# Final stage of a hybrid decoder block: statistics in two groups, three tiles weighted on GpSimd, last down product in 384 and 128 columns

### Which function is being tuned?

```python
h = h + hybrid_mixer(rms_norm(h, norm_mix_w[l]), ...)
h = h + moe_ffn(rms_norm(h, norm_ffn_w[l]), router_w[l], ...)   # top 4 of 32 experts
return rms_norm(h, norm_final_w)

def rms_norm(x, w):
    return x * lax.rsqrt(jnp.mean(x * x, axis=-1, keepdims=True) + RMS_EPS) * w

def expert_block(xb, e):
    h = xb @ gu_w[e] + gu_b[e]
    x_glu = jnp.minimum(h[:, 0::2], SWIGLU_LIMIT)
    x_lin = jnp.clip(h[:, 1::2], -SWIGLU_LIMIT, SWIGLU_LIMIT)
    act = x_glu * jax.nn.sigmoid(SWIGLU_ALPHA * x_glu) * (x_lin + 1.0)
    return act @ dn_w[e] + dn_b[e]
```

### Which lines change?

The eight tiles' statistics are made in two groups of four, each with its own root. Fewer squares stand between the sigmoids of the last expert. VectorE scales and weights tiles 0 to 3 and 7 in one operation each; GpSimd multiplies tiles 4, 5 and 6 by the norm's weights and ScalarE scales them. The second half of the last down product is made as 384 columns and then 128, with the small product that sums the rest rows' squares between them. The rest rows get their output first and are written first.

```diff
-        ACT_TILES = 3
+        EARLY, POOL_TILES = TT // 2, 3
+        LAST = PW // 2
...
-                for k in range(TT - ACT_TILES):
-                    if k < ACT_TILES:
-                        sp.wait_ge(s_sd, 2 * RT + k + 1)
-                        tile_out(k)
-                    sp.wait_ge(s_o, k + 1)
-                    tile_out(ACT_TILES + k)
+                for t in range(EARLY):
+                    sp.wait_ge(s_o, t + 1)
+                    tile_out(t)
+                for k in range(POOL_TILES):
+                    sp.wait_ge(s_sd, 2 * RT + k + 1)
+                    tile_out(EARLY + k)
+                    if k == 0:
+                        sp.wait_ge(s_o, EARLY + 1)
+                        tile_out(TT - 1)
...
+                pool.wait_ge(s_mi, 7 * 16)
+                for t in range(EARLY, EARLY + POOL_TILES):
+                    pool.wait_ge(s_sq2, TT + t + 1)
+                    nc.gpsimd.tensor_tensor(sum_of(t), sum_of(t), nw3, ALU.mult).then_inc(s_pz, 1)
                 for k in range(2):
                     pool.wait_ge(s_out[k], 16 * TT // 2)
-                pool.wait_ge(s_sd, 2 * RT + ACT_TILES + 1)
-                pool.wait_ge(s_o, TT - ACT_TILES + 1)
+                pool.wait_ge(s_o, EARLY + 2)
+                pool.indirect_dma_start(out_pieces, bass.IndirectOffsetOnAxis(ap=idx_s2[:, 0:1], axis=0), Y2, None,
+                                        bounds_check=PIECES * T - 1, oob_is_err=False).then_inc(s_sc, 16)
+                pool.wait_ge(s_sd, 2 * RT + POOL_TILES + 1)
+                pool.wait_ge(s_o, EARLY + 3)
                 pool.indirect_dma_start(out, bass.IndirectOffsetOnAxis(ap=idx_s[:, 0:1], axis=0), Yt, None,
                                         bounds_check=T - 1, oob_is_err=False).then_inc(s_sc, 16)
-                pool.wait_ge(s_o, TT - ACT_TILES + 2)
-                pool.indirect_dma_start(out_pieces, bass.IndirectOffsetOnAxis(ap=idx_s2[:, 0:1], axis=0), Y2, None,
-                                        bounds_check=PIECES * T - 1, oob_is_err=False).then_inc(s_sc, 16)
...
+                def root(k, w):
+                    act.wait_ge(s_ms2, TT + k)
+                    nc.scalar.activation(w, w, ACT.Sqrt).then_inc(s_rt2, 1)
+
+                def row_squares(k, source, width):
+                    act.wait_ge(s_ye, 5 * n + 5 + k)
+                    act.wait_ge(s_sq2, 2 * TT + k - 1)
+                    column = (2, 0, 1, 3)[k - 1]
+                    nc.scalar.activation(sqj3[:, 0:width], source, ACT.Square, accum_out=rows_sq[:, column:column + 1]
+                                         ).then_inc(s_sq2, 1)
+
+                def scaled(k):
+                    act.wait_ge(s_pz, 1 + k + 1)
+                    nc.scalar.activation(sum_of(EARLY + k), sum_of(EARLY + k), ACT.Copy,
+                                         scale=stat3[:, 2, EARLY + k:EARLY + k + 1]).then_inc(s_sd, 1)
+
+                squares = {KT - 3: (0,), KT - 2: (1, 2), KT - 1: (3,)}
                 for f in range(KT):
                     glu_sigmoid(n, f)
-                    if f >= KT - GROUPS:
-                        for t in range(GROUP * (f - KT + GROUPS), GROUP * (f - KT + GROUPS + 1)):
-                            square_sum(t, 2, TT + t)
-                act.wait_ge(s_ms2, TT + 1)
-                nc.scalar.activation(stat3[:, 1, :], stat3[:, 1, :], ACT.Sqrt).then_inc(s_rt2, 1)
-                act.wait_ge(s_nm, 2 * RT + 1)
-                for t in range(ACT_TILES):
-                    act.wait_ge(s_h, TT + t + 1)
-                    nc.scalar.activation(sum_of(t), sum_of(t), ACT.Copy, scale=stat3[:, 2, t:t + 1]).then_inc(s_sd, 1)
-                act.wait_ge(s_sq2, 2 * TT)
-                act.wait_ge(s_ye, 5 * n + 6)
-                nc.scalar.activation(sqj3[:, 0:HALF], rows[:, 0:HALF], ACT.Square, accum_out=rows_sq[:, 0:1]).then_inc(s_sq2, 1)
-                act.wait_ge(s_ye, 5 * n + 7)
-                act.wait_ge(s_sq2, 2 * TT + 1)
-                nc.scalar.activation(sqj3[:, 0:PW], rows2, ACT.Square, accum_out=rows_sq[:, 2:3]).then_inc(s_sq2, 1)
-                act.wait_ge(s_ye, 5 * n + 8)
-                act.wait_ge(s_sq2, 2 * TT + 2)
-                nc.scalar.activation(sqj3[:, 0:HALF], rows[:, HALF:D], ACT.Square, accum_out=rows_sq[:, 1:2]).then_inc(s_sq2, 1)
-                act.wait_ge(s_ms2, TT + 2)
-                nc.scalar.activation(rows_rt[:, :], rows_rt[:, :], ACT.Sqrt).then_inc(s_rt2, 1)
+                    for t in squares.get(f, ()):
+                        square_sum(t, 2, TT + t)
+                root(1, stat3[:, 1, 0:EARLY])
+                for t in range(EARLY, TT):
+                    square_sum(t, 2, TT + t)
+                root(2, stat3[:, 1, EARLY:TT])
                 act.wait_ge(s_nm, 2 * RT + 2)
-                act.wait_ge(s_h, TT + ACT_TILES + 1)
-                nc.scalar.activation(Yt[:, HALF:D], Yt[:, HALF:D], ACT.Copy, scale=rows_rs[:, 0:1]).then_inc(s_sd, 1)
+                scaled(0)
+                row_squares(1, rows2, PW)
+                scaled(1)
+                scaled(2)
+                row_squares(2, rows[:, 0:HALF], HALF)
+                row_squares(3, rows[:, HALF:D - LAST], HALF - LAST)
+                root(3, rows_rt[:, 1:2])
+                row_squares(4, rows[:, D - LAST:D], LAST)
+                root(4, rows_rt[:, 0:1])
+                act.wait_ge(s_nm, 2 * RT + 4)
+                act.wait_ge(s_h, TT + 1)
+                nc.scalar.activation(Yt[:, 0:HALF], Yt[:, 0:HALF], ACT.Copy, scale=rows_rs[:, 0:1]).then_inc(s_sd, 1)
                 act.sem_inc(s_yr, 3)
...
-                def weighted_tile(t):
-                    dve.wait_ge(s_sq2, TT + t + 1)
-                    nc.vector.tensor_tensor(sum_of(t), sum_of(t), nw3, ALU.mult).then_inc(s_h, 1)
+                def mean_of(dst, sums_of_squares):
+                    nc.vector.tensor_scalar(dst, sums_of_squares, 1.0 / D, RMS_EPS, ALU.mult, ALU.add).then_inc(s_ms2, 1)
+
+                def inverse(k, dst, roots):
+                    dve.wait_ge(s_rt2, TT + k)
+                    nc.vector.reciprocal(dst, roots).then_inc(s_nm, 1)
+
+                def row_part(k, dst, product, g):
+                    dve.wait_ge(s_dn, 5 * n + (2, 1, 3, 4)[k - 1])
+                    nc.vector.scalar_tensor_tensor(out=dst, in0=product, scalar=g, in1=dst, op0=ALU.mult, op1=ALU.add
+                                                   ).then_inc(s_ye, 1)
 
                 for f in range(KT):
                     glu(n, n, f)
-                    if f >= KT - ACT_TILES:
-                        weighted_tile(f - KT + ACT_TILES)
+                dve.wait_ge(s_mi, 7 * 16)
+                dve.wait_ge(s_par, (2 + PIECES) * 16)
+                dve.wait_ge(s_sq2, TT + EARLY)
+                mean_of(stat3[:, 1, 0:EARLY], stat3[:, 0, 0:EARLY])
+                inverse(1, stat3[:, 2, 0:EARLY], stat3[:, 1, 0:EARLY])
+                dve.wait_ge(s_nm, 2 * RT + 1)
+                for t in range(EARLY):
+                    scaled_tile(t)
                 dve.wait_ge(s_sq2, 2 * TT)
-                nc.vector.tensor_scalar(stat3[:, 1, :], stat3[:, 0, :], 1.0 / D, RMS_EPS, ALU.mult, ALU.add
-                                        ).then_inc(s_ms2, 1)
-                dve.wait_ge(s_rt2, TT + 1)
-                nc.vector.reciprocal(stat3[:, 2, :], stat3[:, 1, :]).then_inc(s_nm, 1)
-                dve.wait_ge(s_nm, 2 * RT + 1)
-                for t in range(ACT_TILES, TT):
-                    scaled_tile(t)
-
+                mean_of(stat3[:, 1, EARLY:TT], stat3[:, 0, EARLY:TT])
                 dve.wait_ge(s_ls, 16 * TT * TOPK + 32)
                 dve.wait_ge(s_db, 16 * (PIECES + 1) * (n + 1))
                 dve.wait_ge(s_is, 32 * n + 32)
+                ch.link(nc.vector.scalar_tensor_tensor(out=rows2, in0=dnb2, scalar=gate2, in1=rows2, op0=ALU.mult, op1=ALU.add))
+                inverse(2, stat3[:, 2, EARLY:TT], stat3[:, 1, EARLY:TT])
+                row_part(1, rows2, ps[:, 6, 0:PW], gate2)
+                dve.wait_ge(s_nm, 2 * RT + 2)
+                scaled_tile(TT - 1)
                 ch.link(nc.vector.scalar_tensor_tensor(out=rows, in0=dnb, scalar=gate, in1=rows, op0=ALU.mult, op1=ALU.add))
-                ch.link(nc.vector.scalar_tensor_tensor(out=rows2, in0=dnb2, scalar=gate2, in1=rows2, op0=ALU.mult, op1=ALU.add))
-                dve.wait_ge(s_par, (2 + PIECES) * 16)
                 dve.wait_ge(s_scr, n + 1)
-                dve.wait_ge(s_dn, 5 * n + 1)
-                nc.vector.scalar_tensor_tensor(out=rows[:, 0:HALF], in0=ps[:, 2, :], scalar=gate, in1=rows[:, 0:HALF],
-                                               op0=ALU.mult, op1=ALU.add).then_inc(s_ye, 1)
-                dve.wait_ge(s_ye, 5 * n + 6)
-                nc.vector.tensor_tensor(Yt[:, 0:HALF], rows[:, 0:HALF], nw3[:, 0:HALF], ALU.mult)
-                dve.wait_ge(s_dn, 5 * n + 2)
```

(64 more changed lines are left out.)

### What did one profiled run look like?

One profiled execution on the slowest core, in us unless ns is written; L12 is line 12 of the kernel. 1 busy time (PEld: TensorE's weight loads), 2 busy tenths in 40 slices (PEclk: granted clock), 3 DMA queues, 4 the chain that ended last, 5 costly groups with the idle time before them and its releaser, 6 DMA issues.

```text
span 2220.7 us, 50128 instructions
## 1 busy us (share of the span) xinstructions
PE 2155.5 (97%) x19164; PEld 1567.3 (71%) x19165; DVE 1300.2 (59%) x2543; ACT 646.8 (29%) x1161; POOL 352.1 (16%) x356
## 2 busy tenths in 40 slices
PE   8999998899999899999999999999999999999996
PEld 3444445888445777887788877788778877788775
DVE  7776543455655355666656655566655665556664
ACT  3232001444423222222222322222222332223223
POOL 0000001221013111221121211122112211122121
PEclk9999999999998999999999999999999999999998
DMA  3111112333435777988888988799887999789986
GB/s 146 65 48 48 57 57 65 98 106 108 157 115 193 274 282 277 330 306 312 344 281 315 338 330 297 261 328 335 317 318 277 344 341 337 267 297 346 346 314 258
DMA packets 138798, 534.90 MB, mean 241 GB/s; under 512 B 29587, under 2 KB 63527, under 8 KB 89568
## 3 DMA queue, kind: packets, MB, share of 16 engines
q1 hardware_dynamic: 116848, 489.31, 57.0%
q0 software_dynamic: 21904, 44.98, 9.3%
HBM read 484.58 MB, written 40.05 MB: 236 GB/s over the span
## 4 chain that ended last, share of the span: by engine, by line
PE 94%; DVE 2%; issue 2%; DMA 1%; ACT 0%; POOL 0%; SPq 0%; POOLq 0%; DVEq 0%; ACTq 0%
PE ps L2694 42%; PE ps L2737 17%; PE ps L2231 5%; PE ps L2062 5%; PE ps L2513 3%; PE ps L2146 3%; PE ps L2721 2%; PE ps L2330 2%; PE ps L2772 2%; PE ps L2116 1%; PE ps L2504 1%; PE ps L2339 1%; PE ps L2312 1%; DMA arena<-sum_s 1%; PE ps L2344 1%
## 5 line engine op out<-in xcount | busy, mean ns | idle before, releaser
L2694 PE MATMUL ps<-arena 128*128 128x128 f32 (+3 forms) x8192 | 963.8, 280 | 10.4 <-issue 10.4
L2694 PEld LDWEIGHTS ps<-arena 128*128 128x128 f32 x8192 | 957.4, 191 | 22.6 <-issue 22.6
L2737 PE MATMUL ps<-arena 128*64 128x512 f32 x1984 | 393.3, 543 | 2.5
L1916 DVE TENSOR_TENSOR arena<-arena 128x1024 f32<-128x1024 f32 x248 | 294.3, 1218 | 0.0
L2737 PEld LDWEIGHTS ps<-arena 128*64 128x64 f32 x1984 | 140.4, 137 | 206.1 <-issue 187.1
L1192 ACT ACTIVATE arena<-arena 128x160 f32<-128x160 f32 x256 | 86.1, 336 | 644.0 <-DVE arena L1903 644.0
L1903 DVE TENSOR_SCALAR arena<-ps,arena 128x160 f32<-128x160 f32 x256 | 97.7, 382 | 297.6 <-PE ps L2694 296.7
L846 POOL DMA_INDIRECT sum_s<-arena,idx_s x31 | 51.4, 1660 | 892.1 <-ACT arena L1218 892.1
L1201 ACT COPY arena<-arena 128x1024 f32<-128x1024 f32 x186 | 191.4, 1029 | 0.0
L2231 PE MATMUL ps<-arena 128*128 128x512 f32 x280 | 120.6, 592 | 0.8 <-ACT arena L1020 0.8
L1907 DVE SCALAR_TENSOR_TENSOR arena<-arena 128x160 f32<-128x160 f32 x256 | 83.3, 326 | 50.6 <-ACT arena L1192 50.6
(11 more groups left out here) (304 smaller groups left out, 2265.3 us busy)
## 6 DMA issues: line engine op xcount, KB each, us to landing
arena<-gu_w SPq DMA_DIRECT2D x256, 1024.0 KB, 7.3
arena<-dn_w SPq DMA_DIRECT2D x128, 1024.0 KB, 9.8
arena<-dn_b SPq DMA_DIRECT2D x32, 512.0 KB
arena<-w_in_t SPq DMA_DIRECT2D x26, 512.0 KB, 3.2
arena<-arena SPq DMA_DIRECT2D x50, 256.0 KB, 2.7
arena<-w_out SPq DMA_DIRECT2D x2, 2048.0 KB, 12.6
arena<-x SPq DMA_DIRECT2D x8, 512.0 KB, 3.2
xn_s<-arena SPq DMA_DIRECT2D x8, 512.0 KB, 2.7
```

Source lines behind the costliest of these rows:

```text
L1916: nc.vector.tensor_tensor(dst[:, w, :], a[:, w, :], b[:, w, :], op).then_inc(s_ds, 1)
L2694: last = nc.tensor.matmul(ps[:, f % 2, k * C:k * C + size], gslot[f][:, kt, k * P:(k + 1) * P], xT[:, kt, 0:size], start=kt == 0, stop=kt ...
L2737: last = nc.tensor.matmul(ps[rows, bank, 0:width], acts[:, k, :], weights[:, k, :], start=first and k == 0, stop=k == K2 - 1, skip_group_c ...
```

### How fast was the old version?

| What | Value |
|---|---|
| Time, median of 3 | 2222.36 us (2220.97 to 2223.31) |
| Profiled execution | 2222.41 us, span 2220.7 us |
| Busy share PE / DVE / ACT / POOL | 97% / 59% / 29% / 16% |
| Chain that ended last, PE's share | 94% |
| DMA issues in the last 46 us: 8 tiles out, 512 KB each | 4.9 us to landing (median) |

### What was predicted before the run?

The end was taken as set by a chain of squares, root, VectorE's scaled tiles, row work and two indirect writes. -4.9 + 4.0 gave about -0.9 us, with more overlap -1.6: 2220.8 us, range 2217.0 to 2224.0.

### Faster or slower?

Change in run time: +0.17%.

| | before | after |
|---|---|---|
| Time, median | 2223.04 us (19 runs) | 2227.23 us (19 runs) |
| Ratio to before | | 1.0017, interval 1.0010 to 1.0024 |
| Profiled span | 2220.7 us | 2225.8 us |

The change made the kernel slower, by 2.2 to 5.3 us on this interval; the forecast was 1.6 us faster.

The account below looks back on a forecast made before the run.

Parts of the forecast that it names:

- the 0.2% that had a chance of 0.70: Whole kernel's time: within 0.2% of the kernel before, chance 0.70; faster by over 0.2% had 0.22, slower 0.08.
- If the engines run undisturbed, 4.9 us are gained: Last stage: last result at 2206, 3.6 us earlier; with one indirect write off the path, 4.9 us in all.
- start VectorE's tiles 5.3 us sooner: Last stage: VectorE's scaled tiles, begun at 2196.40, can start near 2191.3 with a root for four tiles alone.
- TensorE's wait of 1.64 us: Last gated tiles: TensorE's 1.64 us wait goes, as only one tile's squares stand ahead of the next sigmoid.
- The collision: Last stage: GpSimd multiplies and VectorE operations with two SBUF inputs seem to exclude each other; 556 ns seen against 424.
- the 6.3 us of GpSimd work: Last stage: GpSimd's three multiplies of 1024 columns take about 2.1 us each, 6.3 us together.
- Only 4.0 of the 6.3 us land on VectorE's chain: Last stage: GpSimd's multiplies cost VectorE 4.0 us, since PSUM reads and small operations may run beside them.
- some more overlap: Last stage: more overlap of GpSimd and VectorE takes the sum from about -0.9 us to -1.6.
- One of two indirect writes leaves the path, 1.33 us: Kernel's end: one of the two indirect writes behind the last result comes off the path, 1.33 us.
- The strongest way to the other side: Last stage: VectorE loses all 6.3 us, last 128 columns run late at lower clock, 2224.5 us; slower had chance 0.08.

### Why was the prediction wrong?

The main cause: GpSimd's three multiplies and VectorE's scaled tiles shut each other out, completely. Four scaled tiles took 11.16 us beside three multiplies; with the multiplies left out they took 4.87 us. The last stretch, from the start of the last 112 matmuls of the last expert's gated product (the mark) to the end, took 45.9 us before the change, 48.0 us after it, and 41.6 us with the multiplies left out. The difference on VectorE is 6.3 us, three times the 2.1 us of one multiply. With memsets of 6.60 us on GpSimd in place of the multiplies the tiles again took 4.87 us, so it is not that GpSimd is busy, nor its writes. That its reads of SBUF collide fits this, though no variant had it read alone. The Trainium skill states in "SBUF — State Buffer", section "Who interferes with whom": a VectorE instruction with two SBUF inputs contends with a GpSimd instruction that reads SBUF, not with one that only writes it. These runs agree, by 11.16 against 4.87 us.

The forecast was 2220.8 us, at most 2224.0; the kernel took 2227.23. The ratio, 1.0017, is still within the 0.2% that had a chance of 0.70, but on the slower side, where the forecast was faster. Point by point:

- *If the engines run undisturbed, 4.9 us are gained: the last result 3.6 us earlier, and one indirect write less behind it, 1.33 us.* The total came near, partly by luck. With the multiplies left out the stretch was 4.3 us shorter than before the change, and the timed ratio 0.9979. But the last result came 4.7 us earlier (30.0 us behind the mark against 34.7), and the write gave nothing (below), so two misses nearly cancelled. The statistics in two groups start VectorE's tiles 5.3 us sooner, and TensorE's wait of 1.64 us is gone.
- *The collision, seen from one stretched VectorE operation in the scan (556 in place of 424 ns), and the 6.3 us of GpSimd work.* The mechanism and the 6.3 us were right.
- *Only 4.0 of the 6.3 us land on VectorE's chain, since its reads of PSUM and its small operations may run beside GpSimd.* This step failed. The term was 6.3 us, all of it; the forecast of 2220.8 even went by 3.3 of it, "some more overlap", for which no reason was given. The reads of PSUM stand behind the tiles in VectorE's order, and at the time of the multiplies it had nothing but operations with two SBUF inputs. The two engines took turns, tile, multiply, tile, multiply, and the multiplies were done at 2204.12, before VectorE came to any operation that could have run beside them. Whether overlap is possible had to be read from the order of the instructions, not from the mix of them.
- *One of two indirect writes leaves the path, 1.33 us.* This failed too. Both wait for all eight tiles to have landed, and the last store landed at 2215.49, 0.87 us behind the last result at 2214.62. So both writes were issued behind it, one after the other. Leaving out the multiplies doesn't mend that: the last results were made at 2208.76 and the store landed at 2210.28. The landing of the stores stood nowhere in the sum.
- *The strongest way to the other side: VectorE loses all 6.3 us, the last 128 columns run late at a lower clock, and the kernel takes 2224.5 us.* Both happened. TensorE waited 4.66 us, then took 3.76 us for 16 matmuls of 128 columns at the granted clock of 0.50 (1.2 GHz), where it took 2.03 us at 1.00 (2.4 GHz) without the wait. But that second part is nearly off the path: with these columns made first, the last results came 1.0 us sooner, the last store landed at the same distance from the mark, and the stretch took 47.8 us. The likelihood of the first part was set too low: the stated range ended at 2224.0, below the 2224.5 of this rival. It lies 2.1 us above the 2222.36 us known then, by its terms -4.9 + 6.3 and 0.7 for the clock. That this matches the 2.15 us of the stretch is in part luck: it still took one write off the path.

In sum the stretch got 4.3 us from the new order and gave back 6.4 us to the collision, 2.15 us net. The timed median moved by 4.2 us with an interval of 2.2 to 5.3, so the stretch explains its lower end. For the four variants of the changed kernel the stretch gives all of the timed difference from the kernel before, to within 0.3 us, where each timed difference is known to about 2 us: -4.3 and -4.2 us with the multiplies left out, -3.7 and -3.5 with memsets in their place, -0.8 and -1.0 with the multiplies on VectorE, +1.9 and +1.7 with the last 128 columns made first. So what the changed kernel shows beyond its 2.15 us is more likely scatter than an effect of the change, but that was not shown, and up to 3 us stay without a cause: the profiled pair differs by 2.94 us ahead of the change, where the code is the same, and that part varies from run to run.

### What carries over to other kernels?

An idle GpSimd is no free help while VectorE streams operations with two SBUF inputs: each multiply cost VectorE its full length (2.1 us for 128 x 1024), more than doing it there (1.2 us). With the three multiplies moved to VectorE the stretch was 3.0 us shorter than in the changed kernel, and the kernel took 2222.9 us against 2223.95 before the change, which is within the scatter of the times (ratio 0.9994, interval 0.9984 to 1.0003). When stores are awaited at the end, put the landing of the last one in the sum: stores released apart landed in 2.7 us, the last of four released closely in 5.9, and in 6.0 with the multiplies left out.

### What did the runs show of the hardware?

- VectorE's stream of tiles and GpSimd's of multiplies, each back to back, did not starve each other: they alternated, and VectorE's tiles behind a multiply took 3.36 us each, 1.2 of its own and 2.1 of waiting.
- A memset on GpSimd, which left the tiles alone, seems to have held up one VectorE operation: a tensor_scalar on 4 columns with one SBUF input took 0.56 us from 2199.34 in place of 0.16, until the second of three memsets of 2.20 us each was over (2195.47 + 4.40 = 2199.87). The Trainium skill names tensor_scalar in "SBUF — State Buffer", section "Who interferes with whom", among the operations that can take the ports shared with GpSimd, when their operands meet certain conditions; this one case agrees.
- Of four stores of 512 KB released within 2.5 us, the data moved at 399 GB/s for 5 us, and then their rest at 53 and 27 GB/s for 2.5 us, until the last one had landed.
